# Feed-forward blocks 1 to 7: normed tiles transposed by DMA instead of by TensorE

## What was changed

In blocks 1 to 7 the eight TensorE transposes of a tile and the VectorE eviction are gone. VectorE multiplies by the norm's weight (loaded once as a tile broadcast over the partitions, g2b) in the same instruction that scales the tile to bf16. SyncE then issues one transposing transfer, from xn0 (128x1024 bf16) into the quarter of h2T that belongs to the tile. ScalarE's next square, which overwrites xn0, and VectorE's next scaling wait for that transfer; TensorE waits for four of them at the start of a block. Block 0 keeps its TensorE transposes. One of the two SiLU result buffers moves, since g2b takes its place, and the semaphore of one early load is merged with that of three others (left out below).

```diff
@@ -51,6 +51,7 @@
     wfu_d = dram_in("w_fu", [D, DFF])
     wfd_d = dram_in("w_fd", [DFF, D])
     gf_d = dram_in("gfb", [128, D])
+    g2_d = dram_in("g2b", [128, D])
     cst_d = dram_in("cst", [128, NCST])
     cstb_d = dram_in("cstb", [128, NCSTB], BF16)
     B1_d = dram_in("B1", [128, 1024])
@@ -243,7 +244,8 @@
         aT = view(W2 + 16384, [NMF, FB])
         junk = view(W2 + 38912, [1024])
         gft = view(0, [1024], F32)
-        sgf = [view(6720 + 512, [FB], F32), sgf1]
+        g2b = view(4096, [1024], F32)
+        sgf = [view(W2 + 40960, [FB], F32), sgf1]
 
         nb = [view(R4 + 36864, [1024], F32), view(0, [1024], F32)]
         xnb, junkb = [view(XS_OFF + 16384, [1024]), view(R4 + 45056, [1024])], sgf1.bitcast(BF16)
@@ -291,7 +293,7 @@
         out_done, x2_done = sem("out_done"), sem("x2_done")
         x2_out = [sem("x2_out%d" % k) for k in range(4)]
 
-        gf_in = sem("gf_in")
+        gf_in, h2_in = sem("gf_in"), sem("h2_in")
         wgu_in, wfd_in = [[sem("%s%d" % (w, k)) for k in range(len(CH))] for w in ("wgu_in", "wfd_in")]
         nx_in = [sem("nx_in%d" % k) for k in range(3)]
         rx_in = [sem("rx_in%d" % k) for k in range(3)]
@@ -741,7 +743,7 @@
             PE.wait_ge(xnn_done, j + 1)
             if j >= 2:
                 PE.wait_ge(h2T_done, j - 1)
-            pb, xn = bankb((2 if j < 4 else 6) + j % 2), xnb[j % 2] if j < 4 else xn0
+            pb, xn = bankb(2 + j % 2), xnb[j % 2]
             for k in range(8):
                 ins = PE.transpose(pb[:, k * 128:(k + 1) * 128], xn[:, k * 128:(k + 1) * 128], ident_b)
             ins.then_inc(ntr_done, 1)
@@ -750,7 +752,10 @@
             PE.wait_ge(x2_done, 64)
             PE.wait_ge(t12_done, 128)
             for n in range(NF):
-                PE.wait_ge(h2T_done, 4 * (n + 1))
+                if n == 0:
+                    PE.wait_ge(h2T_done, 4)
+                else:
+                    PE.wait_ge(h2_in, 64 * n)
                 hh = h2T[n % 2]
                 for mo in range(NMF):
                     q = n * NMF + mo
@@ -767,8 +772,6 @@
                     for k in range(8):
                         ins = PE.matmul(bank(2 + mo % 2), lhsT=wfu[mo // 4][:, k, ms], rhs=hh[:, k, :], start=k == 0, stop=k == 7)
                     ins.then_inc(fu_done, 1)
-                    if n + 1 < NF and mo in (5, 9, 13, 17):
-                        pe_ffn_tr(4 * (n + 1) + mo // 4 - 1)
                 for sub in range(4):
                     for half in range(2):
                         r = (n * 4 + sub) * 2 + half
@@ -984,8 +987,10 @@
             if j < 4:
                 if j >= 1:
                     A.wait_ge(sqn_done, j)
+            elif j == 4:
+                A.wait_ge(ntr_done, 4)
             else:
-                A.wait_ge(ntr_done, j)
+                A.wait_ge(h2_in, 16 * (j - 4))
             A.activation(out=junkb if j < 4 else xn0, in_=nslot(j), func=AF.Square, accum_out=ssb[:, 32 + j:33 + j]).then_inc(sqn_done, 1)
 
         def act_ffn():
@@ -1417,16 +1422,21 @@
             DV.wait_ge(rsn_done, j + 1)
             if 2 <= j < 4:
                 DV.wait_ge(ntr_done, j - 1)
-            DV.tensor_scalar(out=xnb[j % 2] if j < 4 else xn0, in0=nslot(j), scalar1=rstd[:, 32 + j:33 + j], scalar2=None,
-                             op0=ALU.mult).then_inc(xnn_done, 1)
+            if j < 4:
+                DV.tensor_scalar(out=xnb[j % 2], in0=nslot(j), scalar1=rstd[:, 32 + j:33 + j], scalar2=None,
+                                 op0=ALU.mult).then_inc(xnn_done, 1)
+            else:
+                if j == 4:
+                    DV.wait_ge(gf_in, 32)
+                else:
+                    DV.wait_ge(h2_in, 16 * (j - 4))
+                DV.scalar_tensor_tensor(out=xn0, in0=nslot(j), scalar=rstd[:, 32 + j:33 + j], in1=g2b,
+                                        op0=ALU.mult, op1=ALU.mult).then_inc(xnn_done, 1)
 
         def dve_evac_n(j):
-            n, sub = j // 4, j % 4
             DV.wait_ge(ntr_done, j + 1)
-            if n >= 2:
-                DV.wait_ge(fu_done, NMF * (n - 1))
-            DV.tensor_tensor(out=h2T[n % 2][:, :, sub * 128:(sub + 1) * 128],
-                             in0=bankb((2 if j < 4 else 6) + j % 2).rearrange("p (k c) -> p k c", k=8),
+            DV.tensor_tensor(out=h2T[0][:, :, j * 128:(j + 1) * 128],
+                             in0=bankb(2 + j % 2).rearrange("p (k c) -> p k c", k=8),
                              in1=gT[1].unsqueeze(2).to_broadcast([128, 8, 128]), op=ALU.mult).then_inc(h2T_done, 1)
 
         def dve_ffn():
@@ -1440,8 +1450,6 @@
                     DV.tensor_tensor(out=aT[:, mo, :], in0=bank(2 + mo % 2), in1=sgf[mo % 2], op=ALU.mult).then_inc(aT_done, 1)
                     if n + 1 < NF and mo in (3, 7, 11, 15):
                         dve_scale_n(4 * (n + 1) + mo // 4)
-                    if n + 1 < NF and mo in (5, 9, 13, 17):
-                        dve_evac_n(4 * (n + 1) + mo // 4 - 1)
                 for sub in range(4):
                     i = n * 4 + sub
                     xr = xs4[1 + i % 3]
@@ -1452,7 +1460,7 @@
                         DV.tensor_tensor(out=xr[:, hs], in0=bank(4 + half), in1=xr[:, hs], op=ALU.add).then_inc(x3_done, 1)
                     DV.wait_ge(rstd3_done, i + 1)
                     if i == 0:
-                        DV.wait_ge(gf_in, 16)
+                        DV.wait_ge(gf_in, 32)
                     DV.scalar_tensor_tensor(out=xr, in0=xr, scalar=rstd[:, 64 + i:65 + i], in1=gft,
                                             op0=ALU.mult, op1=ALU.mult).then_inc(y_done, 1)
 
@@ -1727,7 +1735,17 @@
 
             SP.wait_ge(ntr_done, 4)
             SP.dma_start(out=gft, in_=gf_d).then_inc(gf_in, 16)
+            SP.wait_ge(h2T_done, 4)
+            SP.dma_start(out=g2b, in_=g2_d).then_inc(gf_in, 16)
             SP.wait_ge(out_done, 64)
+
+            def turn_n(j):
+                n, sub = j // 4, j % 4
+                SP.wait_ge(xnn_done, j + 1)
+                if n >= 2:
+                    SP.wait_ge(fu_done, NMF * (n - 1))
+                SP.dma_start_transpose(out=h2T[n % 2][:, :, sub * 128:(sub + 1) * 128], in_=xn0).then_inc(h2_in, 16)
+
             def load_r(i):
                 if i >= 3:
                     SP.wait_ge(y_out[i % 3], 16 * (i // 3))
@@ -1745,6 +1763,8 @@
                         load_n(4 * (n + 1) + s)
                     if s < 3:
                         load_r(4 * n + s)
+                    if n + 1 < NF:
+                        turn_n(4 * (n + 1) + s)
                 for s in range(4):
                     store_y(4 * n + s)
                     if s == 0:
@@ -1822,6 +1842,7 @@
     shared = {
         "w_in": f(w_in)[0], "w_glu": f(w_glu)[0], "w_ab": f(w_attn_branch)[0], "w_sb": f(w_ssm_branch)[0],
         "w_out": f(w_out)[0], "w_fg": f(w_ffn_gate)[0], "w_fu": f(w_ffn_up)[0], "w_fd": f(w_ffn_down)[0],
+        "g2b": np.ascontiguousarray(np.broadcast_to(f(norm2_g).reshape(1, D), (128, D))),
         "gfb": np.ascontiguousarray(np.broadcast_to(f(norm_f_g).reshape(1, D), (128, D))),
         "cst": cst, "cstb": cstb,
         "B1": np.ascontiguousarray(np.concatenate([brT, biT], 0)),
```

More of the change, by code:

```diff
@@ L266, in build @@
         rc_done, attn_done, aotr_done, attnT_done = sem("rc_done"), sem("attn_done"), sem("aotr_done"), sem("attnT_done")
-        bc_in, ca_in, pre_done = sem("bc_in"), sem("ca_in"), sem("pre_done")
+        bc_in, pre_done = sem("bc_in"), sem("pre_done")
         tab_act, tab_dve, tab_ready, tab_step = sem("tab_act"), sem("tab_dve"), sem("tab_ready"), sem("tab_step")
@@ L1133, in coefs @@
             def coefs():
-                DV.wait_ge(ca_in, 16)
+                DV.wait_ge(bc_in, 64)
                 ts(CA, CA, C("sgn2"), ALU.mult)
@@ L1634, in sp_program @@
                     SP.wait_ge(pre_done, 1)
-                    SP.dma_start(out=sgf1, in_=CT1_d).then_inc(ca_in, 16)
+                    SP.dma_start(out=sgf1, in_=CT1_d).then_inc(bc_in, 16)
                 if t == 9:
```

## The program it belongs to

```python
def rmsnorm(x, g):
    xf = x.astype(jnp.float32)
    xf = xf * lax.rsqrt(jnp.mean(xf * xf, axis=-1, keepdims=True) + RMS_EPS)
    return (xf * g.astype(jnp.float32)).astype(x.dtype)
...
        x = x + merged @ w_out[layer]
        h2 = rmsnorm(x, norm2_g[layer])
        x = x + (jax.nn.silu(h2 @ w_ffn_gate[layer]) * (h2 @ w_ffn_up[layer])) @ w_ffn_down[layer]
    return rmsnorm(x, norm_f_g)
```

## Baseline

| | |
|---|---|
| Median of 3 runs | 1915.89 us (1914.94 to 1917.04) |
| Span of the profiled execution, slowest core | 1915.9 us |
| Spans of the 8 cores | 1908.0 to 1915.9 us |
| PE busy | 1813.5 us (95%) |
| DVE busy | 911.5 us (48%) |
| ACT busy | 679.5 us (35%) |
| POOL busy | 451.5 us (24%) |
| Share of PE in the chain that ended last | 82% |

### Its profile

One profiled execution on the slowest core, in us unless ns is written; L12 is line 12 of the kernel. 1 busy time (PEld: TensorE's weight loads), 2 busy tenths in 40 slices (PEclk: granted clock), 3 DMA queues, 4 the chain that ended last, 5 costly groups with the idle time before them and its releaser, 6 DMA issues.

```text
span 1915.9 us, 30863 instructions; the slowest of 8 cores (1908.0 to 1915.9 us)
## 1 busy us (share of the span) xinstructions
PE 1813.5 (95%) x10344; PEld 914.9 (48%) x10344; DVE 911.5 (48%) x1443; ACT 679.5 (35%) x1178; POOL 451.5 (24%) x465
## 2 busy tenths in 40 slices
PE   5989799789899899999999999999999999999998
PEld 3656455445555554444444444444444444444443
DVE  4887588638788734655643232322323223232222
ACT  3644498758788751001012121221212112121111
POOL 2000588635454432434330000000000000000000
PEclk9999899899999999999999999999999999999999
DMA  9533423674554467999888120212102021120201
GB/s 234 178 104 99 96 99 115 157 170 146 162 154 136 135 167 216 269 237 284 239 165 163 45 88 23 77 34 76 56 34 88 12 84 49 44 81 16 80 1 55
DMA packets 99083, 223.76 MB, mean 117 GB/s; under 512 B 22392, under 2 KB 57780, under 8 KB 92212
## 3 DMA queue, kind: packets, MB, share of 16 engines
q1 hardware_dynamic: 61012, 153.07, 24.7%
q0 software_dynamic: 24768, 28.88, 10.8%
q10 hardware_dynamic: 13152, 39.85, 5.8%
HBM read 174.07 MB, written 76.01 MB: 131 GB/s over the span
## 4 chain that ended last, share of the span: by engine, by line
PE 82%; issue 4%; DVE 4%; ACT 3%; DMA 3%; POOL 1%; SPq 1%; DVEq 0%; ACTq 0%; POOLq 0%
PE psum L763 16%; PE psum L782 16%; PE psum L768 16%; PE psum L592 9%; PE psum L717 6%; PE psum L703 6%; PE psum L432 2%; PE psum L472 2%; PE psum L689 2%; PE psum L609 1%; DMA arena<-kps 1%; PE psum L475 1%; PE psum L404 1%; SPq L350 1%; DMA tabs<-arena 1%
## 5 line engine op out<-in xcount | busy, mean ns | idle before, releaser
L763 PE MATMUL psum<-arena 128*128 128x512 bf16 x1408 | 332.6, 379 | 1.4 <-DVE arena L1404 1.3
L768 PE MATMUL psum<-arena 128*128 128x512 bf16 x1408 | 332.6, 379 | 0.0
L1440 DVE TENSOR_TENSOR arena<-psum,arena 128x512 bf16<-128x512 f32 x176 | 121.7, 691 | 425.0 <-PE psum L768 416.7
L782 PE MATMUL psum<-arena 128*128 128x512 bf16 x1408 | 305.2, 379 | 0.0
L998 ACT ACTIVATE arena<-psum 128x512 f32<-128x512 f32 x176 | 105.0, 597 | 448.0 <-PE psum L763 446.3
L592 PE MATMUL psum<-arena 128*128 128x512 bf16 x1024 | 234.8, 382 | 18.7 <-ACT arena L921 17.4
L768 PEld LDWEIGHTS psum<-arena 128*128 128x128 bf16 x1408 | 137.8, 98 | 166.1
L782 PEld LDWEIGHTS psum<-arena 128*128 128x128 bf16 x1408 | 137.7, 98 | 166.2
L1557 POOL TENSOR_SCALAR arena<-arena 128x1 f32<-128x1 f32 x64 | 12.1, 190 | 864.4 <-ACT arena L1006 537.4
L763 PEld LDWEIGHTS psum<-arena 128*128 128x128 bf16 x1408 | 136.5, 98 | 161.3 <-issue 2.3
L592 PEld LDWEIGHTS psum<-arena 128*128 128x128 bf16 x1024 | 98.8, 98 | 132.9 <-issue 27.6
(11 more groups left out here) (145 smaller groups left out, 2307.1 us busy)
## 6 DMA issues: line engine op xcount, KB each, us to landing
arena<-x SPq DMA_DIRECT2D x64, 512.0 KB, 6.6
arena<-x2s SPq DMA_DIRECT2D x64, 512.0 KB, 4.3
tabs<-arena SPq DMA_DIRECT2D x16, 1024.0 KB, 4.2
arena<-tabs SPq DMA_DIRECT2D x32, 512.0 KB
sgs<-arena ACTq DMA_DIRECT2D x16, 1024.0 KB, 5.7
arena<-sgs SPq DMA_DIRECT2D x16, 1024.0 KB, 11.3
x2s<-arena ACTq DMA_DIRECT2D x32, 512.0 KB, 8.5
y<-arena SPq DMA_DIRECT2D x32, 512.0 KB, 2.6
```

The lines of the kernel that those rows point to most:

```text
L763: ins = PE.matmul(bank(mo % 2), lhsT=wfg[mo // 4][:, k, ms], rhs=hh[:, k, :], start=k == 0, stop=k == 7)
L768: ins = PE.matmul(bank(2 + mo % 2), lhsT=wfu[mo // 4][:, k, ms], rhs=hh[:, k, :], start=k == 0, stop=k == 7)
L782: ins = PE.matmul(bank(4 + half), lhsT=aT[:, mo, sub * 128:(sub + 1) * 128], rhs=wfd[mo // 4][:, mo % 4, half * 512:(half + 1) * 512], sta ...
L1440: DV.tensor_tensor(out=aT[:, mo, :], in0=bank(2 + mo % 2), in1=sgf[mo % 2], op=ALU.mult).then_inc(aT_done, 1)
```

## A guess before measuring

The prediction took TensorE to bound the feed-forward stage, so removing 28 x 0.44 = 12.3 us of transposes, with the added loop costing nothing, gave 1915.9 - 12.3 = 1903.6 us. It predicted 1904 us, range 1901 to 1917 us.

## Measured

Run time stayed within half a per cent, up by 0.25%.

The changed kernel took 1920.32 us (median) where the kernel before took 1915.28 us in the same set of runs: ratio 1.0025, with a 95% interval of 1.0016 to 1.0033. It is slower by a quarter of a per cent (0.0025 x 1915.3 = 4.8 us) instead of faster by 12 us. (The medians are over all executions; the ratio leaves out those in which the cores of a die ran markedly slower at a lower clock.)

A forecast was written before the change was run, and what follows sets the result against it.

The forecast's parts named there:

- The bound and the removed work: Feed-forward stage: TensorE is the bound, busy 90.00 of 90 us; 28 transpose groups of 0.44 us leave, 12.3 us.
- the added loop: Feed-forward tile preparation: transfer, load, square and statistics, scaling; about 3.5 us beside the two transfers, 13.8 us allowed.
- the 10.3 us that four chunks leave: Feed-forward stage: time left for transposing transfer and load together, from four chunks' 13.8 us less about 3.5 us.
- The strongest way to the other side: Feed-forward: transfer plus load take 16 us, ScalarE delays gating sigmoids, about 10 us seven times, near 1970 us; slower 0.20.

## Afterwards

### Why the prediction was wrong

**The bound and the removed work were right.** TensorE is the bound in the feed-forward stage, and a group of eight transposes cost it 0.44 us. From the end of block 0's chunks to the end of the span the changed kernel wins 854.2 - 843.4 = 10.8 us, and within 0.2 us the same on every core, where 24 groups x 0.44 us make 10.6. With five of the six chunks of the down-projection weight left out of both kernels, the change is worth 12.6 us (give or take 5), where the forecast had 28 x 0.44 = 12.3.

**The step that failed is the price of the added loop.** The added loop is that the next tile's square overwrites the bf16 tile that is being transposed, and its load is queued behind the transfer. The prediction gave the transposing transfer 3 to 6 us and the load behind it 4.3 us, a median over the whole kernel, and set their sum against the 10.3 us that four chunks leave. In blocks 1 to 6 that holds: the transfer lands in 3.1 us. In block 0, during which the tiles of block 1 are prepared, the first transfer took 18.6 us, and the load issued behind it landed 19.8 us after its own issue (1001.14 to 1020.91). Transfer and load together took 21.6 us for the first tile (999.35 to 1020.91) and 15.0 us for the second (1024.64 to 1039.64), against those 10.3. TensorE waited 11.34 + 3.42 = 14.8 us there, and lost some 3 us more in the slower matmuls after the waits; less the 4 x 0.44 us of transposes that block 0 no longer holds, that is 78.0 + 14.8 + 3 - 1.8 = 94.0 us, against the 94.2 us measured.

**The cause is the traffic of the weight loads, and it was shown.** From 985 to 1045 us the queue that carries the weights kept the 16 DMA engines 77.6% busy in the changed kernel. With one of the six chunks of the down-projection weight loaded (this queue then at 24.6%), the same four transfers landed in at most 4.9 us on the slowest core (9.2 on any), and the kernel ran 0.57% faster than the one before (ratio 0.9943), against 0.25% slower with all of them. With only the four tiles that are prepared during block 0 given back to TensorE, the kernel was 0.45% faster (ratio 0.9955).

The signs were in the profile before. It is not so that all weights lie in SBUF during the whole stage, as the description of the kernel before has it: POOL issues four of the six down-projection chunks only from 991.56 us on, inside block 0, and the six take 38 to 52 us to land. The page's slices of 47.9 us show the DMA engines 8 or 9 tenths busy from 766 to 1054 us, and the seven loads of 985 to 1045 us landed in a median of 8.9 us, twice the figure used.

```profile
DMA  9533423674554467999888120212102021120201
...
991.56 2.94 POOL L1593 DMA_DIRECT2D arena<-w_fd  x4 [16.68 <-DMA x2s<-arena]
...
arena<-x2s SPq DMA_DIRECT2D x7, 512.0 KB, 8.9
```

**Why a small transfer suffers so much** is suggested by the queues' packets from 998 to 1022 us, in the changed kernel and then in the kernel before (q0 carries the weights, q1 SyncE's transfers; packets, MB, share of the 16 engines).

```profile
q0 software_dynamic: 1907, 3.56, 90.1%
q1 hardware_dynamic: 1280, 1.11, 19.7%
```

```profile
q0 software_dynamic: 2181, 2.99, 83.5%
q1 hardware_dynamic: 546, 2.01, 24.7%
```

SyncE's queue had about the same share of the engines, 20 and 25%, but moved 1.11 MB instead of 2.01, in packets that are smaller on average. The whole kernel has 51,976 - 22,392 = 29,584 more packets under 512 B, about 28 transfers x 1024 packets, so 256 B each. A load of 512 KB is some 128 packets of 4 KB (from 985 to 1045 us the seven loads of the kernel before make up most of 1008 packets and 3.67 MB). The Trainium skill, "DMA: Bandwidth & Descriptors", section "Queues, rings and completion order", states that a DMA engine goes round its queues packet by packet. If a packet of these rows is what the engine takes at one turn, a transfer waits once per packet of its own. The counts fit that roughly: while the first transfer was on its way (999.35 to 1017.95 us) 1511 packets of q0 and 1115 of q1 passed, and beside the second 988 and 1136. An estimate from these rows: 1024 packets on 16 engines are 64 turns, and 18.6 us / 64 = 0.29 us a turn. This account is argued, not shown, since no run varied the number of packets; the runs show only that the weight loads are what the transfers wait for.

**The strongest way to the other side was named with the right mechanism and the wrong reach.** As the strongest case for a slower kernel the prediction had ScalarE's queue holding back the SiLU once transfer and load together take 16 us. This came true, for block 0 alone. It was sized as if all seven blocks paid some 10 us each, at 1970 us; one block that paid 16.2 us (14.3 by the medians of the cores) is enough to lose the whole gain. Taking ScalarE's square off the bf16 tile was no cure: with the load issued first and the square writing elsewhere, VectorE, whose scaling still writes that tile, waited 10.63 us for the transfer, and the ratio was 1.0029 (0.9999 to 1.0058). A second bf16 tile, which would take this wait off VectorE as well, was not tried.

### What to carry to other kernels

Price a new transfer from the stage with the most traffic that it will run in, not from a median over the kernel: here it took 3.1 us in six blocks and 18.6 us in the one where weights were still landing. Look at its packets as well as its bytes when another queue is busy; that their number is what made this transfer slow is likely here, but not shown. Where a repeated change wins a little each time, ask which repetition differs, and leave that one out; here that turned 0.25% slower into 0.45% faster.

### What the runs showed of the hardware

A transposing transfer of 128x1024 bf16 within SBUF (256 KB) landed 3.1 us after its issue on quiet DMA engines, where a plain load of 512 KB took 4.2 us. The Trainium skill, "Advanced Engine Details and Errata", section "X-Bar Transpose (TRN2)", states that transposing transfers on this chip are as fast as regular ones. In the quiet blocks this holds only roughly: from issue to landing the transfer moved 256 KB in 3.1 us and the load twice that in 4.2. Beside the weight loads it does not hold, and the measurement decides: 18.6 us for the transfer, and 8.5 to 9 us for a plain load of twice its size.

TensorE's granted clock averaged 0.66 over the stretch 1012 to 1022 in which it was idle, and 0.57 from 1022 to 1026 (half of full speed is the lower level, 1.2 GHz). Eight matmuls read 3.23 us there and 1.89 us at 2.4 GHz, so the stall cost more than its own length: 14.8 us of waits brought some 3 us of slower matmuls.
